# Hybrid convolution and dilated-attention layer on eight cores: the first loads on another queue and rounded on the engines

**Profile.** The page is one execution under the profiler, slowest core; times in us unless marked ns, Lnnn a source line. Parts: engine busy times, 40 slices in busy tenths (PEclk is TensorE's granted clock), DMA queues, the critical chain, the costliest instruction groups (busy, mean ns, idle before and its releaser), DMA issues.

```text
span 923.1 us, 15745 instructions; the slowest of 8 cores (921.4 to 923.1 us)
## 1 busy us (share of the span) xinstructions
PE 898.4 (97%) x5904; PEld 510.8 (55%) x5904; DVE 478.2 (52%) x686; ACT 349.8 (38%) x514; POOL 74.3 (8%) x87
## 2 busy tenths in 40 slices
PE   3999999999999999999999999999999999999995
PEld 2786765558585876555555554445444444444442
DVE  3233446835475545945775455544733333333686
ACT  0103348642535235756552222222422222222576
POOL 5000000000000000000000000000000000000276
PEclk9999999999999999999999999999999999999998
DMA  9996112111200212111222222112195122200284
GB/s 128 159 166 97 24 24 35 24 24 24 47 13 1 47 24 35 25 23 24 47 47 47 31 39 46 32 32 42 29 219 141 31 38 40 41 1 1 95 293 182
DMA packets 21816, 55.81 MB, mean 60 GB/s; under 512 B 1776, under 2 KB 9968, under 8 KB 21360
## 3 DMA queue, kind: packets, MB, share of 16 engines
q0 software_dynamic: 16560, 36.97, 25.3%
q1 hardware_dynamic: 4896, 17.33, 5.4%
q10 hardware_dynamic: 288, 0.52, 0.2%
HBM read 83.39 MB, written 8.39 MB: 99 GB/s over the span
## 4 chain that ended last, share of the span: by engine, by line
PE 94%; DMA 2%; issue 1%; ACT 1%; DVE 1%; POOL 0%; DVEq 0%; ACTq 0%; POOLq 0%
PE pp L529 87%; PE pp L621 5%; PE pp L603 3%; DMA wr<-ws 2%; DVE ys L864 1%; ACT PT L669 0%; ACT L665 0%; DVE ob L874 0%; POOL xC L941 0%; ACT L669 0%; DVE PT L780 0%; DVEq L998 0%; ACT junk L722 0%; ACT junk L734 0%; POOL wr L937 0%
## 5 line engine op out<-in xcount | busy, mean ns | idle before, releaser
L529 PE MATMUL pp<-xC,wr 128*128 128x512 bf16 (+1 forms) x2560 | 538.4, 369 | 0.8 <-DMA wr<-ws 0.8
L529 PEld LDWEIGHTS pp<-xC,wr 128*128 128x128 bf16 x2560 | 247.8, 98 | 270.9 <-issue 4.2
L669 ACT ACTIVATE PT<-pp 128x1024 bf16<-128x1024 f32 x96 | 93.0, 1021 | 102.7 <-PE pp L603 102.6
L529 PE MATMUL pp<-wr,xC 128*128 128x256 bf16 x768 | 88.3, 276 | 13.2 <-DMA xC<-xo 13.2
L763 DVE CAST V<-pp 128x512 bf16<-128x512 f32 (+1 forms) x74 | 48.3, 654 | 87.3 <-PE pp L529 85.7
L529 PEld LDWEIGHTS pp<-wr,xC 128*128 128x128 bf16 x768 | 81.3, 120 | 19.4 <-issue 13.8
L937 POOL DMA_DIRECT2D wr<-ws x54 | 28.9, 536 | 747.7 <-PE pp L529 552.7
L849 DVE TENSOR_TENSOR mS<-pp,gcS 128x512 f32<-128x512 f32 x32 | 22.1, 692 | 119.0 <-PE pp L529 119.0
L780 DVE TENSOR_TENSOR PT<-PT,mk_bf 128x1024 bf16<-128x1024 bf16 x96 | 65.3, 689 | 18.9 <-ACT PT L669 17.7
L654 ACT ACTIVATE KT<-pp 128x512 bf16<-128x512 f32 x72 | 41.4, 580 | 79.4 <-PE pp L529 79.4
L697 ACT ACTIVATE gcS<-pp,cst_sb 128x512 f32<-128x512 f32 x32 | 22.0, 687 | 112.1 <-PE pp L529 112.1
(11 more groups left out here) (59 smaller groups left out, 687.1 us busy)
## 6 DMA issues: line engine op xcount, KB each, us to landing
wr<-ws POOLq DMA_DIRECT2D x42, 512.0 KB, 5.9
xt<-xtok SPq DMA_DIRECT2D x16, 512.0 KB, 5.2
out<-ob SPq DMA_DIRECT2D x14, 512.0 KB, 2.9
xH<-xh POOLq DMA_DIRECT2D x4, 1024.0 KB, 56.2
wr<-ws POOLq DMA_DIRECT2D x8, 384.0 KB, 6.1
xC<-xo POOLq DMA_DIRECT2D x4, 512.0 KB, 17.3
xC<-xo POOLq DMA_DIRECT2D x2, 1024.0 KB, 33.0
wo<-wo POOLq DMA_DIRECT2D x2, 1024.0 KB, 20.8
```

Of the source, the lines that this page charges most:

```text
L529: inst = e.matmul(ps[bank][:, c0:c0 + n], lhs[k], rhs[k], start=(k == 0), stop=(k == len(lhs) - 1))
L669: e.activation(out=PT[h][:, :], in_=pp[h][:, :], func=AF.Exp).then_inc(p_exp, 1)
```

**Timings so far.**

- time, median of 3 runs: 924.55 us (924.26 to 925.8)
- the profiled execution: 924.59 us, its span 923.1 us
- TensorE busy: 898.4 us, 97% of the span
- VectorE, ScalarE, GpSimd busy: 478.2, 349.8, 74.3 us
- granted TensorE clock, mean of core 2: 0.997
- TensorE idle before matmuls, piece 0 and weights 1: 13.2 and 0.8 us
- HBM read, written: 83.39 MB, 8.39 MB

**Reference program.**

```python
proj = jnp.einsum('bsd,de->bse', x, w_in)            # x: 1 x 16384 x 1024, w_in: 1024 x 10752
q, k, v, g_att, h_c, b_c, c_c, g_conv, gate_logits = jnp.split(proj, idx, axis=-1)
# mixer B, three head groups (window, dilation) = (128, 1), (512, 4), (2048, 16)
for gi, (window, dilation) in enumerate(ATT_GROUPS):
    o, l = dilated_window_attention(q[:, :, gi], k[:, :, gi], v[:, :, gi], window, dilation)
    ...
mix = jax.nn.softmax(jnp.stack(lses), axis=0)
att = jnp.sum(mix[..., None] * outs, axis=0).reshape(b, s, ATT_OUT_WIDTH)
y_att = jnp.einsum('bse,ed->bsd', att * jax.nn.silu(g_att), w_att_out)
# mixer A
conv = causal_short_conv(c_c * h_c, conv_w)
y_conv = jnp.einsum('bse,ed->bsd', (b_c * conv) * jax.nn.silu(g_conv), w_conv_out)
# merge, output projection, norm
g_c, g_a = jnp.split(jax.nn.sigmoid(gate_logits + b_gate), 2, axis=-1)
out = jnp.einsum('bsd,de->bse', g_c * y_conv + g_a * y_att, w_o)
return layer_norm(DN_ALPHA * x + out, ln_g, ln_b)
```

**Change tried.** Weights 0, piece 0, weights 1 and weights 2 are loaded as f32 by the sync queue, into buffers that are used later, and rounded to bf16 by VectorE and ScalarE, which count semaphores that TensorE waits on (`STAGED` says how many for each half). GpSimd's other loads begin when the first half of weights 1 is there. The ones columns are written by GpSimd, behind its first loads. TensorE runs 18 products of zeros into PSUM bank 7 ahead of the first product and 3 between the "lo" and the "hi" ones. K and Q of piece 0 go in halves, and step 1 computes Q and K of the own tokens before K of the halo.

```diff
@@ -191,7 +191,10 @@
         pairs = p4[2 * (w + 1):2 * (w + 1) + 2]
         if w < 2:
             first = v_jobs(0, 1, [(b,) for p in pairs for b in p])
-            first, rest = (first, kq + v1) if w == 0 else (first + kq, v1)
+            first, rest = (first, v1) if w == 0 else (first + kq, v1)
+            if w == 0:
+                out += [(("WARM", 18), "")] + [(j, "lo") for j in first] + [(("WARM", 3), "")] + [(j, "hi") for j in first]
+                first = kq
             out += [(j, "lo") for j in first] + [(j, "hi") for j in first]
         else:
             rest = v_jobs(0, 1, pairs) + kq + v1
...
@@ -200,7 +203,8 @@
     out += [(j, "all") for j in v_jobs(0, 2, p16[8:16])]
     out += [(("XP",), "")]
     out += [(j, "all") for j in [("K", 0, 0)] + v_jobs(0, 1, p4[0:2]) + v_jobs(0, 0, p1[0:1])]
-    fill = [qk_jobs(1) + v_jobs(0, 2, p16[0:8]),
+    k16 = [("K", 1, ti) for ti in range(8)]
+    fill = [[("Q", 1, w) for w in range(4)] + k16[4:] + k16[:4] + v_jobs(0, 2, p16[0:8]),
             qk_jobs(2) + g_jobs(0),
             qk_jobs(3),
             qk_jobs(4),
...
@@ -340,6 +344,8 @@
 
 
 LOADS, PLACE = load_plan()
+STAGED = {LOADS[0][0]: {"lo": (1, 0), "hi": (0, 1)}, ("O", 0): {"lo": (2, 2), "hi": (3, 3)},
+          LOADS[1][0]: {"lo": (4, 4), "hi": (5, 5)}, LOADS[2][0]: {"lo": (6, 0), "hi": (0, 6)}}
 
 
 def build():
...
@@ -390,13 +396,20 @@
         sg = [at(f"sg{i}", o_c + 8192 + 2048 * i, [128, 512], F32) for i in range(2)]
         assert o_c + 12288 <= o_v1
         KT = [at(f"KT{i}", take(8192), [128, 2 * TOK], BF16) for i in range(2)]
+        o_kt1 = top[0] - 8192
         QT = [at(f"QT{i}", take(4096), [128, TOK], BF16) for i in range(2)]
+        o_qt1 = top[0] - 4096
         o_pt = take(4096)
         PT = [at(f"PT{h}", o_pt + 2048 * h, [128, 1024], BF16) for h in range(2)]
         o_ua = take(16384)
         Uacc = at("Uacc", o_ua, [128, 2, TOK], F32)
-        gatt = at("gatt", take(8192), [128, TOK], F32)
-        rz = at("rz", take(2048), [128, 512], F32)
+        o_ga = take(8192)
+        gatt = at("gatt", o_ga, [128, TOK], F32)
+        o_rz = take(2048)
+        rz = at("rz", o_rz, [128, 512], F32)
+        zeros = at("zeros", o_rz, [128, 512], BF16)
+        f_x = at("first_x", o_ua, [128, 8, 512], F32)
+        f_w = [at(f"first_w{i}", o, [128, UW], F32) for i, o in enumerate((o_ga, o_kt1, o_qt1))]
         mk = at("mk_bf", take(2048), [128, MKW], BF16)
         Uf = at("Uf", take(2048), [128, 512], F32)
         assert top[0] <= 229344, top
...
@@ -505,14 +520,25 @@
         def tensor(e):
             seen = set()
 
-            def weights_there(u):
-                if u not in seen:
+            def rounded(what, part):
+                for p in (("lo", "hi") if part == "all" else (part,)):
+                    for name, sem_of, n in zip(("round_v", "round_a"), (round_v, round_a), STAGED[what][p]):
+                        if not any((name, m) in seen for m in range(n, 7)):
+                            seen.add((name, n))
+                            e.wait_ge(sem_of, n)
+
+            def weights_there(u, part):
+                if u in STAGED:
+                    rounded(u, part)
+                elif u not in seen:
                     seen.add(u)
                     slot, n = PLACE[u]
-                    e.wait_ge(w_in[slot], 16 * n)
+                    e.wait_ge(w_in[slot], 16 * (n - 1 if slot < 3 else n))
 
             def own_there(w, part):
-                for p in (("all",) if w > 1 else ("lo", "hi") if part == "all" else (part,)):
+                if w == 0:
+                    rounded(("O", 0), part)
+                for p in () if w == 0 else (("all",) if w > 1 else ("lo", "hi") if part == "all" else (part,)):
                     if ("O", w, p) not in seen:
                         seen.add(("O", w, p))
                         e.wait_ge(xo_in[w, p], 16)
...
@@ -532,9 +558,15 @@
             v_have = 0
             for job, part in WORK:
                 kind = job[0]
+                if kind == "WARM":
+                    if "zeros" not in seen:
+                        seen.add("zeros")
+                        e.wait_ge(zero_out, 1)
+                    for _ in range(job[1]):
+                        e.matmul(ps[7][:, :], zeros[:, 0:128], zeros[:, :], start=True, stop=True)
                 if kind in PROJ:
                     b, u = BANK[job], unit_of(job)
-                    weights_there(u)
+                    weights_there(u, part)
                     if part != "hi" and BEFORE[job] is not None:
                         e.wait_ge(*emptied(BEFORE[job]))
                 if kind == "V":
...
@@ -615,6 +647,9 @@
                         e.wait_ge(v_out, need)
                     if BEFORE[job] is not None:
                         e.wait_ge(*emptied(BEFORE[job]))
+                    if "ones" not in seen:
+                        seen.add("ones")
+                        e.wait_ge(ones_out, 3)
                     e.wait_ge(p_msk, N_EXP["EXP", s, jj, h])
                     for i in range(8):
                         c0, vo = (i // 2) * 128, vb[i] * 384 + hl * 192 + 64 * h
...
@@ -636,7 +671,18 @@
 
 
         def scalar(e):
-            e.wait_ge(cst_in, 16)
+            e.wait_ge(zero_out, 1)
+            e.activation(out=Uf[:, 0:1], in_=zeros[:, 0:1], func=AF.Copy)
+            e.wait_ge(f0_in, 16)
+            e.activation(out=wr[0][:, 1024:UW], in_=f_w[0][:, 1024:UW], func=AF.Copy).then_inc(round_a, 1)
+            for i, k in enumerate((2, 6)):
+                e.wait_ge(fx_in[i], 16)
+                e.activation(out=xO[:, 0, k:k + 2, :], in_=f_x[:, k:k + 2, :], func=AF.Copy).then_inc(round_a, 1)
+            for i, c in enumerate((512, 1536)):
+                e.wait_ge(f1_in[i], 16)
+                e.activation(out=wr[1][:, c:c + 512], in_=f_w[1][:, c:c + 512], func=AF.Copy).then_inc(round_a, 1)
+            e.wait_ge(f2_in, 16)
+            e.activation(out=wr[2][:, 1024:UW], in_=f_w[2][:, 1024:UW], func=AF.Copy).then_inc(round_a, 1)
             for job, part in WORK:
                 kind = job[0]
                 if kind in ("K", "Q", "G", "H", "S", "GLC", "GLA") and part != "lo":
...
@@ -742,21 +790,28 @@
 
 
         def vector(e):
-            for g in (1, 0, 2):
-                ones = V[g][:, :].rearrange("p (b c) -> p b c", c=192)[:, :, 64:128]
-                e.memset(ones, 1.0).then_inc(ones_out, 1)
+            e.memset(zeros[:, :], 0.0).then_inc(zero_out, 1)
+            e.wait_ge(f0_in, 16)
+            e.tensor_copy(out=wr[0][:, 0:1024], in_=f_w[0][:, 0:1024]).then_inc(round_v, 1)
+            for i, k in enumerate((0, 4)):
+                e.wait_ge(fx_in[i], 16)
+                e.tensor_copy(out=xO[:, 0, k:k + 2, :], in_=f_x[:, k:k + 2, :]).then_inc(round_v, 1)
+            for i, c in enumerate((0, 1024)):
+                e.wait_ge(f1_in[i], 16)
+                e.tensor_copy(out=wr[1][:, c:c + 512], in_=f_w[1][:, c:c + 512]).then_inc(round_v, 1)
             for job, part in WORK:
                 kind = job[0]
                 if part == "lo":
                     continue
+                if kind == "V" and N_V[job] == 5:
+                    e.wait_ge(f2_in, 16)
+                    e.tensor_copy(out=wr[2][:, 0:1024], in_=f_w[2][:, 0:1024]).then_inc(round_v, 1)
                 if kind in ("V", "PV", "C", "B", "CO", "AO"):
                     e.wait_ge(mm, MM[job])
                     b = BANK[job]
                 if kind == "V":
                     _, half, g, blocks = job
                     nb = len(blocks)
-                    if half == 0 and N_V[job] == 1:
-                        e.wait_ge(ones_out, 3)
                     o_ap = V[g][:, blocks[0] * 384:(blocks[0] + nb) * 384].rearrange("p (b c) -> p b c", c=192)
                     o_ap = bass.AP(tensor=o_ap.tensor, offset=o_ap.offset, ap=[list(o_ap.ap[0]), [192, 2 * nb], [128, 2], [1, 64]])
                     i_ap = ps[b][:, 0:256 * nb].rearrange("p (b h c) -> p b h c", h=2, c=64)
...
@@ -944,11 +999,7 @@
             def load_halo(w):
                 e.dma_start(out=xH[:, w, :, :], in_=xh_d[w].rearrange("p (k c) -> p k c", c=512)).then_inc(xh_in[w], 16)
 
-            load_w(LOADS[0])
-            load_own(0, "lo")
-            load_own(0, "hi")
-            load_w(LOADS[1])
-            load_w(LOADS[2])
+            e.wait_ge(f1_in[0], 16)
             load_own(1, "lo")
             load_own(1, "hi")
             load_own(2, "all")
...
@@ -959,6 +1010,9 @@
             load_w(LOADS[4])
             for w in (2, 1, 0):
                 load_halo(w)
+            for g in (1, 0, 2):
+                ones = V[g][:, :].rearrange("p (b c) -> p b c", c=192)[:, :, 64:128]
+                e.memset(ones, 1.0).then_inc(ones_out, 1)
             for entry in LOADS[5:]:
                 if entry[0] == "WO":
                     e.wait_ge(at_out, 16)
...
@@ -975,6 +1029,16 @@
 
 
         def sync(e):
+            def first_w(i, c0, n, arrived):
```

(15 more changed lines are left out.)

**Estimate beforehand.** TensorE bounds the kernel (busy 97%), arrivals only its first 23 us. Products with weights 2 end near 22.9 us instead of about 26.7: 3.8 us, less about 0.8 for sharing, giving 921.5 us, range 919.3 to 924.2.

**Effect.** The edit cost 0.91% of the run time.

The changed kernel takes 935.62 us in the median of ten executions (925.84 to 936.54), the kernel before 924.59 us. The ratio of the means (933.0 and 924.6 us) is 1.0091, with a 95% interval of 1.0062 to 1.0119: slower by 0.9%, where I had forecast 921.5 us. The times fall into two groups: 925.84, 925.96 and 926.13 us, and seven from 935.44 to 936.54 us (mean 935.96). In each of the seven, one core or two span 933.7 to 935.0 us, not the same ones from run to run, and all others at most 924.7 us. So two things are to be explained: about 10.0 us (935.96 - 925.98) on 9 of 80 core executions, and 1.4 us (925.98 - 924.59) on the rest.

A forecast was written before the change was run, and what follows sets the result against it.

The forecast's parts named there:

- loads that arrive earlier: Front of the kernel: the sync queue carries the first 5 MB, and the whole stream comes 4 to 5 us earlier.
- a small loss by sharing: Cast loads beginning at about 16 us share the engines with weights 2; about 0.8 us of the gain taken back.
- an awake TensorE: First products: with the engine awake, those of V start near 10.3 us and end near 15.1.
- the sum: Front of the kernel: products with weights 2 end near 22.9 us instead of about 26.7; 3.8 us, less about 0.8.
- rounding adds about 1.2 us: Weights and piece 0 at the front: rounding after the loads land adds about 1.2 us.
- 3.0 us a MB: First loads: the hardware queue moves f32 at 348 GB/s, 3.0 us a MB, against 3.3 for the cast queue.
- About 1.9 us go to a slow start of the engine: TensorE's first 32 products of 256 columns: 3.58 and 2.12 us, where the same form later takes 1.91 us.
- My strongest way to no gain: At 19 to 26 us: sharing delays weights 2 and piece 1 by 3 us or more, idle time returns; 924.5 us.

**Why the prediction was wrong.**

The forecast was 921.5 us (919.3 to 924.2), faster by about 3 us, from loads that arrive earlier, a small loss by sharing, and an awake TensorE. The kernel took 935.62 us, against 924.59 before. Below, weights 0, 1 and 2 are the first three blocks of weights, and pieces 0 and 1 the first two blocks of 512 tokens, in the order in which TensorE uses them.

- **The main cause was not in the sum: VectorE's copy and GpSimd's work shut each other out.** The sum had "rounding adds about 1.2 us", and nothing for the memsets of V's ones columns that the change gives to GpSimd. VectorE rounds its half of weights 2 by a copy from SBUF to SBUF at 21 to 22 us, just as GpSimd issues its cast loads and then writes the ones columns for 7.55 us. The copy takes 0.69 to 0.79 us on seven cores and 10.99 us on the eighth of the profiled execution, ending 0.55 us after GpSimd's unbroken row of DMA issues and memsets; TensorE waits 11.5 us for it. One or two of eight cores lost about 10 us in seven of ten executions, and the slowest core sets the time: 935.96 us on average with a hit core, 925.98 without. With 5.31 us of further memsets in that row, the executions that were hit lay 15.3 us above the others instead of 10.0. With the ones columns written before the loads, no execution was hit (926.18 us); with ScalarE doing those copies alone, none either (926.46 us). So the price of the rounding was GpSimd's row, not the copy's own length.
- **How it compares with the rule.** The Trainium skill, "SBUF — State Buffer", section "Who interferes with whom", has VectorE's copies in the two-port modes and GpSimd's instructions contend for one pair of ports, whoever comes first holding it for its whole instruction. With the ones columns written first the trace agrees: on seven cores VectorE's copy of weights 0 began during the last memset, which ends at 8.60 us, and all seven ended at 9.13 or 9.14 us. In the changed kernel it differs in the length: the wait lasted through the rest of one DMA issue, three more and three memsets in a row, 10.99 us in all. And most copies that began beside a DMA issue were hardly held (0.69 to 0.79 us).
- **"3.0 us a MB": the rate of the hardware queue was mis-sized.** I took 348 GB/s from its rows of the kernel before, which are nearly all loads of x and stores behind 668 us. In the changed kernel the loads moved 270 to 308 GB/s between 4 and 18 us on the eight cores, with the DMA engines fully busy (share 0.98 to 1.01), while the cast queue before had read 310 to 324 GB/s (155 to 162 of bf16) between 8 and 24 us. Weights 0, the halves of piece 0, weights 1 and 2 were there at 8.0, 11.8, 15.5, 19.2 and 21.7 us on core 0 where I had 6, 9, 12, 15 and 18. The early start gained something (core 4 had 1.7 MB by 8 us where it had had 1.2), and the slower stream took most of it back: weights 1 were there at 18.4 us on the mean of the cores, where before TensorE's wait for them had ended at 18.9. Rounding a half of them (0.6 us) took the rest. TensorE started the products of weights 2 at 22.7 us on the mean of the cores not hit, where I had 19.3 and the kernel before has 22.4.
- **The start of the cast loads was a gap, not a sharing.** I took 0.8 us off because GpSimd's cast loads, begun at about 16 us, would share the engines with weights 2. In fact they began at 17.1 to 18.5 us on seven of eight cores, too late: between 20 and 22 us the DMA share fell to 0.66 and 0.71 on two cores, and the first half of piece 1 landed at 27.4 us on core 0, after the 26.2 us at which that core had used it before. With the ones columns first and these loads begun 1.65 us earlier (15.88 us for 17.53 on core 0) the share stayed above 1.0 on all cores, no core waited for piece 1, and the kernel took 924.76 us instead of 926.18: as much as the 1.4 us by which the change is slower where no core is hit.
- **"About 1.9 us go to a slow start of the engine": off the path.** I counted on 18 products of zeros to take that away. On core 0 they end at 7.9 us, 5 us before the first products, which again run at half pace (3.47 us for sixteen, granted clock 0.88 on average from 4 to 18 us; 1.91 to 3.58 us on the eight cores). With the ones columns first and the cast loads begun earlier, 36 zeros instead of 18 bring the sixteen to 1.91 us on every core, and the kernel gains nothing (ratio to the kernel before 1.0005, against 1.0002). With the 18, each core began the products of weights 2 within 0.4 us of the end of their rounding, so a quicker start had next to nothing left to gain and only lengthens the waits for loads.
- **What held.** TensorE bounds the kernel, and a shift at the front goes through to the end undamped: +1.3 us at the first scores product became +1.4 us at the end. The new order of step 1 left no wait for the halo. My strongest way to no gain, idle time back at 19 to 26 us with 924.5 us, named about the right place for the cores that are not hit, but by sharing and not by a gap, and no term of it could give 935 us.

So with the lock-out and the gap both taken away the whole change is worth nothing (1.0002, 0.9993 to 1.0012). The likeliest reason is that about 6 MB of f32 must be read up to the first half of piece 1 on either queue, and that the rate of reading sets when TensorE can run through; no run varied either, so this is argued and not shown. Left open is what decides which core loses: casts that started beside the same DMA issues mostly slipped in. Also open is whether a cast beside DMA issues alone can be held. In the two profiles with 18 zeros and the ones columns first, the longest of sixteen took 0.80 us. With the cast loads begun earlier, GpSimd's row ended at 24.4 to 25.7 us, so a cast held to its end would have been over 2 us late, and none of 80 core executions spans over 924.0 us. With the later start three of ten executions have a core at 925.3 to 925.6 us, and no trace shows why.

**What to carry to other kernels.**

Where a VectorE copy from SBUF to SBUF on the critical path runs beside GpSimd's work, as here, price it by the rest of GpSimd's unbroken row and not by its own length; keep long memsets out of that row, or give the copy to ScalarE. Eight cores and a rare event make a common one, so look at the span of every core before reading the median. When the front of a kernel is bound by loads, price a new queue from rows of the same stretch and load, and count a quicker compute step as a gain only if the next arrival does not swallow it.

**What the runs showed of the hardware.**

- A f32 to bf16 copy of VectorE that began during a memset of GpSimd waited for its end: seven casts on seven cores that began at 6.8 to 8.3 us, within a memset from 5.08 to 8.60 us, took 0.84 to 2.33 us instead of 0.69. That the hold can last over a whole row is shown by the one cast of 10.99 us and by the loss that grew from 10.0 to 15.3 us with the row.
- VectorE's casts that read PSUM were not held. On core 0, GpSimd's memsets run from 27.10 to 34.65 us, and four evictions of V keep their pace (1.74 us; 1.73 us for the same four at 42.20 us on core 1, without memsets):

```profile
27.10 7.55 POOL L1015 MEMSET V<- 128x2560 bf16 x3
...
31.68 1.74 DVE L818 CAST V<-pp 128x256 bf16<-128x256 f32 x4 [4.30 <-PE pp L555]
```

- A hardware queue copying f32 on all eight cores at once read no faster than the casting software queue had: 270 to 308 GB/s a core (4 to 18 us, cast loads beside it at the end) against 310 to 324 (8 to 24 us of the kernel before).
